# A hybrid layer's 32 experts: loop written out, routing stage rearranged, rows gathered in float32

## The edit

Five things. The three passes of the loop are written out on all engines. The gather takes `hn` and `gsel` as float32, one product instead of two float32r ones, and the split of `hn` on GpSimd is gone. The eight embedding products go from the routing stage into every third expert, through bank `b_gx`. In the routing stage the gates are spread first and copied by ScalarE, the start of the sums (`start_sums`) is ahead of the ranks, and the block list is made after expert 3 instead of ahead of expert 0. The transfer of the embedding's gate weights (`pgw`, 4.19 MB) goes from ahead of expert 4's weights to behind expert 28's, and the fourth slot is filled once `hn` is turned. The products that closed the sums run only where further blocks exist.

```diff
+EMB = [3 * k + 2 for k in range(KD)]
@@ fills
-        for f in [("pp", k) for k in range(KD - 1)] + [("rank", 0), ("pp", KD - 1)]:
-            section_one(f, "dve" if f[0] == "rank" else "act")
+        section("rank", "dve", 1)
+        section("gate", "act", 2)
         section("key", "dve", 2)
         section("xs", "act", 2)
-        section("gate", "dve", 2)
@@ transfers
                 if e == RING - 1:
-                    sp.wait_ge(acc_full, index[("pp", KD - 1)] + 1)
+                    sp.wait_ge(acc_full, index[("hn", 5)] + 1)
                 load_gu(e, slot(e), gu_landed[slot(e)])
                 load_d(e, slot(e), d_landed[slot(e)])
-            sp.wait_ge(hn_split, 6)
-            sp.wait_ge(gsel_ready, 1)
-            for j in range(2):
-                sp.dma_start(pgw[:, j, :, :], ...).then_inc(pgw_landed, 16)
-            with sp.Fori(0, E // RING - 1) as i:
-                for j in range(RING):
-                    ...
+            for e in range(RING, E):
+                sp.wait_ge(gu_full, e + 1 - RING)
+                load_gu(e, slot(e), gu_landed[slot(e)])
+                sp.wait_ge(y_full, e + 1 - RING)
+                load_d(e, slot(e), d_landed[slot(e)])
+                if e == E - GRP:
+                    sp.wait_ge(pp_taken, KD)
+                    sp.wait_ge(blk_done, 1)
+                    for j in range(2):
+                        sp.dma_start(pgw[:, j, :, :], ...).then_inc(pgw_landed, 16)
@@ TensorE
-            pe.wait_ge(wpp_landed, 16)
-            embeddings(range(KD - 1))
+            start_sums(xT).then_inc(sums_begun, 1)
             pe.wait_ge(m32_ready, 1)
             ...
             fill(("rank", 0), mms)
-            embeddings(range(KD - 1, KD))
@@ gather
                 for c, k in enumerate(ks):
                     for i in range(3):
-                        for q, part in enumerate((hn_hi, hn_lo)):
-                            last = pe.matmul(bk[:, c * width:(c + 1) * width], part[:, i, k * P:k * P + P], picks[:, i, 0:width],
-                                             start=(i == 0 and q == 0), stop=(i == 2 and q == 1))
+                        last = pe.matmul(bk[:, c * width:(c + 1) * width], hn[:, i, k * P:k * P + P], picks[:, i, 0:width],
+                                         start=(i == 0), stop=(i == 2))
@@ turn
                 gate_up(s, xb[...]).then_inc(gu_full, 1)
+                if e in EMB:
+                    k = EMB.index(e)
+                    pe.wait_ge(wpp_landed, 16)
+                    pe.wait_ge(xb_ready, e)
+                    for c in range(2):
+                        last = pe.matmul(b_gx[:, 0:T], wpp[:, c, k * P:k * P + P], pT[:, c, :], start=(c == 0), stop=(c == 1))
+                    last.then_inc(pp_full, 1)
                 ...
-                else:
-                    start_sums()
                 ...
+                    if e in EMB:
+                        pe.wait_ge(pp_taken, EMB.index(e) + 1)
                     b = 2 * (j % GRP)
                     gather(b_gx, (b, b + 1), gsel[:, 1 - parity], P).then_inc(gx_full, 1)
@@ after the routing
+            pe.wait_ge(gates_ready, 1)
+            spread("gate", 8)
             pe.wait_ge(keys_ready, 1)
             spread("key", 10)
-            pe.wait_ge(hn_split, 6)
+            moved(pe, ("hn", 5))
             pe.wait_ge(gsel_ready, 1)
             for b in range(2):
                 fill(("xs", b), ...)
-            spread("gate", 8)
             for e in range(GRP):
                 turn(e, e, 1, 1)
-                if e == 2:
+            for e in range(GRP, E):
+                turn(e, e, e // RING + 1, e // GRP + 1 if e < E - GRP else None)
+                if e == GRP:
                     pe.wait_ge(xb_ready, e + 1)
                     pe.wait_ge(blk_done, 1)
                     ...
-            with pe.Fori(0, (NG - 2) // 2) as i:
-                for j in range(2 * GRP):
-                    turn(...)
-            for e in range(E - GRP, E):
-                turn(e, GRP + e % RING, E // RING, None)
@@ ScalarE
-            for k in range(KD):
-                take(("pp", k), (ppr[:, k, :], wide(("pp", k))))
+            for q in range(2):
+                f = ("gate", q)
+                take(f, (sl[:, 2 + q, 0:TP], ...), (sl[:, 2 + q, TP:2 * TP]..., ...))
@@ ScalarE, turn
+                if e in EMB:
+                    act.wait_ge(pp_full, EMB.index(e) + 1)
+                    act.activation(ppr[:, EMB.index(e), :], b_gx[:, 0:T], ACT.Copy).then_inc(pp_taken, 1)
@@ GpSimd
-            for n in range(6):
-                ...
-                go(pool.tensor_copy(mine(hn_hi), a))
-                pool.tensor_tensor(mine(hn_lo), a, mine(hn_hi).bitcast(F32), ALU.subtract).then_inc(hn_split, 1)
@@ VectorE
-            for q in range(2):
-                f = ("gate", q)
-                ...
...
-            dve.sem_inc(blk_done, 1)
+            weights_for(0, 0)
+            for e in range(GRP):
+                turn(e, e, 0)
+            list_blocks()
+            for e in range(GRP, E - GRP):
+                turn(e, e, e // GRP)
```

More of the change, by code:

```diff
@@ L98, in hybrid_step @@
         eps = new("eps", [P, 1])
+        pT = new("pT", [P, 2, T])
         xT = new("xT", [P, KD, T])
@@ L196, in hybrid_step @@
         assert plan["ed3"][1] <= plan["wring"][1]
-        hn_lo = new("hn_lo", [P, 3, D], F32R)
+        hn = new("hn", [P, 3, D])
         pgw = new("pgw", [P, 2, KD, 512])
@@ L200, in hybrid_step @@
         sel = new("sel", [P, 2, 512])
-        sel_two = new("sel_two", [P, 512])
         xb = new("xb", [P, 2, KD, P])
[L203 to L235, removed]
         ios = new("ios", [P, P])
@@ L250, in hybrid_step @@
         wli = new("wli", [1, MAXB + 1], I32)
-        assert base[0] <= plan["hn_hi"][0], (base[0], plan["hn_hi"])
+        assert base[0] <= nc.sbuf_usable_end, base[0]
+        base[0] = plan["xT"][0]
+        sel_two = new("sel_two", [P, 512])
+        gsel = new("gsel", [P, 2, 3, P])
+        gs_one = new("gs_one", [P, 3, P])
+        yb = new("yb", [P, QC])
+        assert base[0] <= plan["xT"][1]
+        sq1 = at("sq1", [P, KD, T], plan["xq"][0])
+        wpp = at("wpp", [P, 2, D], plan["pgw"][0])
+        base[0] = plan["wpp"][1]
+        lg = new("lg", [P, 3, G + E])
+        r4 = new("r4", [P, 3, 4, G])
+        r8 = new("r8", [P, 3, 8, EG])
+        pick = new("pick", [P, 2, 3, E])
+        m32 = new("m32", [P, 3, E])
+        pos = new("pos", [P, 3, E])
+        tri = new("tri", [P, P])
+        io4 = new("io4", [P, G])
+        io8 = new("io8", [P, EG])
+        ioq = new("ioq", [P, GRP])
+        valid = new("valid", [P, 3])
+        lgT = at("lgT", [G + E, 3 * P], plan["pt"][0] + 64)
+        assert base[0] <= plan["lgT"][0] and plan["lgT"][1] <= min(plan["pt"][1], plan["pgw"][1])
+        ioe = new("ioe", [MAXB, JX, E])
+        ioj = new("ioj", [MAXB, JX, E])
+        cnt = new("cnt", [P, E])
+        assert base[0] <= plan["lgT"][0]
+        blk = new("blk", [MAXB, 4, JX, E])
+        assert base[0] <= plan["pgw"][1], base[0]
+        ppr = at("ppr", [P, KD, T], plan["ed3"][1])
         pg_hi = at("pg_hi", [P, 2, KD, 512], plan["egu0"][0], F32R)
@@ L259, in hybrid_step @@
         x4 = at("x4", [P, KD, T], plan["x_lo"][1])
-        sqm = at("sqm", [P, KD, T], plan["hn_lo"][0])
+        sqm = at("sqm", [P, KD, T], plan["hn"][0])
         assert plan["x4n"][1] <= plan["egu2"][0] and plan["x4"][1] <= plan["ed2"][1]
@@ L433, in hybrid_step @@
         sq1_ready = sem("sq1_ready"); gx_ready = sem("gx_ready"); lg_full = sem("lg_full"); lgT_ready = sem("lgT_ready"); rc_ready = sem("rc_ready")
-        hn_split = sem("hn_split"); pg_upper = sem("pg_upper"); pg_lower = sem("pg_lower"); x3_hi = sem("x3_hi"); x3_lo = sem("x3_lo"); x3_whole = sem("x3_whole"); pgw_landed = sem("pgw_landed")
+        pg_upper = sem("pg_upper"); pg_lower = sem("pg_lower"); x3_hi = sem("x3_hi"); x3_lo = sem("x3_lo"); x3_whole = sem("x3_whole"); pgw_landed = sem("pgw_landed")
         ss2_full = sem("ss2_full"); ss3_full = sem("ss3_full"); root2 = sem("root2"); pgs_ready = sem("pgs_ready")
         root3 = sem("root3"); gfin_landed = sem("gfin_landed"); y_rows = sem("y_rows"); x3_sq = sem("x3_sq"); x4_sq = sem("x4_sq")
-        sums_full = sem("sums_full"); keys_ready = sem("keys_ready"); scn_step = sem("scn_step"); sel_step = sem("sel_step"); kx_step = sem("kx_step")
+        sums_begun = sem("sums_begun"); x3_kept = sem("x3_kept"); sums_closed = sem("sums_closed"); pp_full = sem("pp_full"); pp_taken = sem("pp_taken")
+        gates_ready = sem("gates_ready"); keys_ready = sem("keys_ready"); scn_step = sem("scn_step"); sel_step = sem("sel_step"); kx_step = sem("kx_step")
         match_step = sem("match_step"); xb_step = sem("xb_step"); xb_keys = sem("xb_keys"); xb_gx = sem("xb_gx"); xb_sel = sem("xb_sel")
@@ L526, in _ @@
                 if e == RING - 1:
-                    sp.wait_ge(acc_full, index[("pp", KD - 1)] + 1)
```

(128 more changed lines are left out.)

8 lines of the change are left out of this document (removed).

## What the kernel has to compute

```python
def hierarchical_moe(h, w_rg, b_rg, w_re, b_re, w_gate, w_up, w_down):
    g_sel = argmax(h @ w_rg + b_rg)                  # one of 4 groups
    top_v, top_i = top_k(e_logits of that group, 2)  # two of its 8 experts
    top_w = softmax(top_v) * p_grp
    for e in range(32):
        he = silu(h @ w_gate[e]) * (h @ w_up[e])     # 1024 -> 256
        out += combine[:, e:e + 1] * (he @ w_down[e])
x = x + hierarchical_moe(rms_norm(x, g_ffn), ...)
x = x + sigmoid(rms_norm(x, g_ple) @ w_ple_gate) * (p @ w_ple_proj)
```

## Where the time went without the edit

| | before |
|---|---|
| median of three runs | 829.42 us |
| the profiled execution | 829.14 us |
| its span | 827.4 us |
| TensorE busy | 749.6 us (91%) |
| VectorE, ScalarE busy | 423.0 us (51%), 256.9 us (31%) |
| mean granted TensorE clock | 0.967 |
| transpose of line 901, expert 0, 4, 28, 31, starts at | 533.25, 563.67, 748.77, 771.68 us |
| distance of two such transposes inside a pass | 6.7 us |
| moved from 480 to 760 us | 106.49 MB |

### Profiler output for the unedited kernel

One profiled execution on the slowest core, in us unless ns is written; L12 is line 12 of the kernel. 1 busy time (PEld: TensorE's weight loads), 2 busy tenths in 40 slices (PEclk: granted clock), 3 DMA queues, 4 the chain that ended last, 5 costly groups with the idle time before them and its releaser, 6 DMA issues.

```text
span 827.4 us, 16407 instructions
## 1 busy us (share of the span) xinstructions
PE 749.6 (91%) x7028; PEld 632.0 (76%) x7028; DVE 423.0 (51%) x850; ACT 256.9 (31%) x473; POOL 79.4 (10%) x116
## 2 busy tenths in 40 slices
PE   6799999999899998999999986999978987997894
PEld 3699879787787787889999864777756765775783
DVE  3649623375463643974547445644532442556743
ACT  4452634233222323433434351111111110115343
POOL 3000030004012030010000142000000000000311
PEclk9999999999999999999999997999987998999897
DMA  9542424247146284445444139999998998996001
GB/s 276 152 144 65 121 89 142 63 136 260 51 154 216 66 266 139 164 160 154 153 153 153 51 139 387 405 418 417 418 419 336 408 421 324 418 419 244 2 1 63
DMA packets 72174, 177.22 MB, mean 214 GB/s; under 512 B 6356, under 2 KB 51764, under 8 KB 59813
## 3 DMA queue, kind: packets, MB, share of 16 engines
q1 hardware_dynamic: 66516, 155.99, 51.1%
q0 software_dynamic: 5584, 20.15, 7.1%
HBM read 165.15 MB, written 10.97 MB: 213 GB/s over the span
## 4 chain that ended last, share of the span: by engine, by line
PE 78%; DVE 9%; ACT 6%; issue 3%; DMA 3%; POOL 0%; DVEq 0%; SPq 0%; ACTq 0%
PE bank L580 10%; PE bank L581 10%; PE bank L582 10%; PE bank L895 7%; PE bank L885 6%; PE bank L923 4%; PE bank L926 4%; PE bank L908 4%; ACT w_hi L1073 2%; DVE w_lo L1534 2%; PE bank L743 2%; PE bank L673 2%; ACT pg_hi L1294 1%; PE bank L1021 1%; PE bank L901 1%
## 5 line engine op out<-in xcount | busy, mean ns | idle before, releaser
L1534 DVE TENSOR_TENSOR w_lo<-wring,w_hi 128x1024 fp32r<-128x1024 f32 x84 | 103.6, 1236 | 144.9 <-ACT w_hi L1073 144.7
L580 PE MATMUL bank<-h_hi,w_hi 128*128 128x320 f32 x448 | 142.9, 319 | 6.2 <-DVE h_lo L1522 5.2
L1073 ACT ACTIVATE w_hi<-wring 128x1024 fp32r<-128x1024 f32 x84 | 88.4, 1056 | 191.3 <-PE bank L582 191.3
L581 PE MATMUL bank<-h_lo,w_hi 128*128 128x320 f32 x448 | 139.9, 312 | 0.0
L582 PE MATMUL bank<-h_hi,w_lo 128*128 128x320 f32 x448 | 139.5, 311 | 0.0
L580 PEld LDWEIGHTS bank<-h_hi,w_hi 128*128 128x128 f32 x448 | 85.4, 191 | 18.0 <-issue 15.2
L895 PE MATMUL bank<-egu,xb 128*32 128x128 f32 x2048 | 71.6, 291 | 18.4 <-issue 16.9
L581 PEld LDWEIGHTS bank<-h_lo,w_hi 128*128 128x128 f32 x448 | 85.4, 191 | 0.2 <-issue 0.2
L582 PEld LDWEIGHTS bank<-h_hi,w_lo 128*128 128x128 f32 x448 | 85.2, 190 | 0.0
L895 PEld LDWEIGHTS bank<-egu,xb 128*32 128x32 f32 x2048 | 64.4, 115 | 25.7 <-issue 18.8
L1936 DVE TENSOR_TENSOR sg<-sg,bank 128x64 f32<-128x64 f32 x32 | 7.0, 220 | 77.0 <-ACT sg L1282 77.0
(11 more groups left out here) (406 smaller groups left out, 1361.1 us busy)
## 6 DMA issues: line engine op xcount, KB each, us to landing
wring<-in_w_in_dram SPq DMA_DIRECT2D x32, 1024.0 KB, 5.3
egu<-in_w_gate_dram SPq DMA_DIRECT2D x32, 1024.0 KB, 9.5
egu<-in_w_up_dram SPq DMA_DIRECT2D x32, 1024.0 KB, 11.6
ed<-in_w_down_dram SPq DMA_DIRECT2D x32, 1024.0 KB, 10.0
cbuf<-in_state_mlstm_C_dram POOLq DMA_DIRECT2D x8, 1024.0 KB, 7.9
out_dram<-cbuf POOLq DMA_DIRECT2D x8, 1024.0 KB, 4.9
wring<-in_w_sout_dram SPq DMA_DIRECT2D x4, 1024.0 KB, 5.2
wring<-in_w_a_dram SPq DMA_DIRECT2D x4, 1024.0 KB, 5.2
```

The source lines that it names most:

```text
L580: pe.matmul(bk[:, 0:T], w[:, k, 0, :], hi[:, k, 0:T], start=(k == 0), stop=False)
L581: pe.matmul(bk[:, 0:T], w[:, k, 0, :], lo[:, k, 0:T], start=False, stop=False)
L1073: last = act.activation(hi[:, :, c, :], w[:, :, c * P:c * P + P], ACT.Copy)
L1534: last = dve.tensor_tensor(lo[:, :, a], w[:, :, a], hi[:, :, c, :].bitcast(F32), ALU.subtract)
```

## Expected

TensorE's chain of waits, 6.7 us per expert, was taken to bound the expert stage. 829 - 16 - 23 + 9 + 11 = 810 us, or about 800 us with unchanged gather cost; put at 806 us, range 797 to 817.

## On the chip

Change in run time: -2.6%.

The changed kernel takes 808.11 us (median of four runs, 807.19 to 809.65) beside 830.17 us for the kernel before on the same chip: a ratio of 0.974 with a 95% interval of 0.971 to 0.977, so about 22 us less. The profiled execution has a span of 806.0 us against 827.4 us.

The account below looks back on a forecast made before the run.

Parts of the forecast that it names:

- The mechanism: Expert stage: TensorE's chain of waits bounds it at 6.7 us per expert; the ring runs down during passes, refills in gaps.
- Two gaps fall away, 23 us: Expert loop: two ends of passes vanish, each 5.24 and 2.71 us of "issue" plus slow products, about 11.6 us.
- The first expert starts 16 us earlier: Ahead of the experts: embedding products gone, gates' products forward, block list back; first transpose at about 517 instead of 533.25 us.
- Eight embedding products in the experts, 9 us: Expert stage: eight embedding products, 4 instructions of about 0.28 us each, add 9 us.
- The gather as float32 costs 0.4 us more per expert, 11 us: Gather in 28 experts: 12 instructions at 157 ns instead of 1.49 us for twelve, adding 11 us.
- The queue as a cap: End of expert stage: 106 MB at 419 GB/s end at about 741 us; last transpose not before 742, saving capped at 29.
- The other side, straight code that stalls under a full queue: Written-out experts: 2.71 us stall in every second expert, some 33 us more, about 839 us; slower was given 0.04.

## Looking back

### Why the prediction was right, and which of its steps were not

The forecast was 806 us with a range of 797 to 817 us; 808.1 us was measured. The mechanism held, and two of its terms were off in opposite directions, so that the closeness of the number is in part luck.

**Main cause.** The loop over experts 4 to 27 ran in three passes, and each of the two jumps back cost TensorE 11.4 to 12.3 us: 5.24 and 2.71 us of "issue" with half-pace products behind them. With nothing but the loop written out the kernel took 813.0 us against 828.0 us, 15 of the 22 us. With the loop back in the changed kernel the time was 828.4 us, no gain at all; but about 7 us of that are from embedding products and a block list that had to be moved for it, so the loop alone accounts for some 13 of those 20 us. The rest of the change brings the other 5 to 7 us. By the profiles 2.5 us of this are there at the last expert, though the first one starts 17 us earlier (the embedding products and the gather take 11 us of that back, the wait for transfers and its half-pace products the rest), and 2.7 us lie behind it, where the kernel with only its loop written out ran its last weighted sum at half pace (3.85 us instead of 2.22 us) and closed the sums by products of their own. Which of the other four parts of the change brings how much is not shown: no run takes them apart.

**Two gaps fall away, 23 us: right.** Where the loop of the kernel before was written out and 29 MB of down weights were left out of the queue, the way from expert 4 to 28 became 23.7 us shorter, and the kernel took 807.2 us. With all bytes expert 28 came 18.6 us earlier than before, with fewer bytes 24.8 us.

**The first expert starts 16 us earlier: the size right, in part by luck.** It was 17.3 us (533.25 to 516.0 us), and 18.6 to 19.5 us in three further kernels with the same routing stage. The forecast took VectorE's masks to be there at about 500 us and the first transpose 17 us behind them. But the masks came at 504.6 us in the kernel before and at 496.1 us in the changed one:

```profile
504.30 0.26 DVE L1862 TENSOR_TENSOR m<-m,valid 128x96 f32<-128x96 f32 x1
```

So of the 17.3 us 2.0 us are from an earlier end of the mixer in this execution, 6.4 us from faster operations of VectorE, which the forecast didn't have, 7.1 us from the ranks that no longer wait behind the embedding products, and only 1.8 us from what comes behind the ranks: there the block list is gone (5 us), but the 24 products that spread gates and keys took 6.93 us at half pace, against 3.89 us at the upper clock, in the profiled execution of the changed kernel without its later down weights. In the kernel before, VectorE's small operations were slow while GpSimd split `hn`:

```profile
491.38 1.28 POOL L1494 TENSOR_TENSOR hn_lo<-hn,hn_hi 128x512 fp32r<-128x512 f32 x1
```

```profile
491.39 0.17 DVE L1832 TENSOR_REDUCE r<-lg 128x3 f32<-128x12 f32 x1
491.59 1.10 DVE L1833 TENSOR_TENSOR r<-lg,r 128x12 f32<-128x12 f32 x1
492.72 0.52 DVE L1834 TENSOR_SCALAR r<-r 128x12 f32<-128x12 f32 x1
```

and in the changed kernel, without the split:

```profile
489.39 0.17 DVE L1825 TENSOR_REDUCE r<-lg 128x3 f32<-128x12 f32 x1
489.59 0.17 DVE L1826 TENSOR_TENSOR r<-lg,r 128x12 f32<-128x12 f32 x1
489.79 0.17 DVE L1827 TENSOR_SCALAR r<-r 128x12 f32<-128x12 f32 x1
```

The same operation on 12 elements takes 1.10 and 0.17 us. The reduction, before GpSimd's operation or beside it, takes 0.17 us in both. No run isolates this; it rests on the two traces. The Trainium skill, "SBUF — State Buffer", section "SBUF: two separate sides", says that VectorE and GpSimd share a pair of ports, which one of them holds for a whole instruction while the other waits, among others where VectorE has two inputs in SBUF and GpSimd reads SBUF. This trace agrees with it: the operation of 1.10 us ends at 492.69 us, GpSimd's beside it (491.38 us and 1.28 us) at 492.66 us.

**Eight embedding products in the experts, 9 us: right.** They take 1.27 us each, 10.2 us.

**The gather as float32 costs 0.4 us more per expert, 11 us: wrong.** This is the step that missed most. The price was taken from the products that spread gates and keys (157 ns an instruction). Twelve instructions of the gather take 1.53 us after 1.49 us before, 1.1 us over 28 experts. One float32 product is two instructions, as many as the two float32r products it replaces, and each takes nearly as long (128 and 124 ns). The spreading products have one column, repeated 128 times, as their weights, and they stayed slower in the changed kernel too: 162 ns at the upper clock, in the same execution without the later down weights. Why is open. The sum with 1.1 us for this term would have been 800 us.

**The queue as a cap: right in kind, too small in size.** The forecast let the queue bind only where the rest of the sum fell below 800 us, with the last transpose no earlier than 742 us. The transfers did run at 419 GB/s without a dip, and they ended near 743 us. The Trainium skill, "DMA: Bandwidth & Descriptors", section "Measured (HBM→SBUF, 128 partitions, SWDGE, issued from GpSimd)", gives 425 GB/s for a transfer of 16 MB by one core alone; the trace's 419 GB/s, in transfers of 1 and 2 MB one behind the other, is within 2% of it. But the last transpose came at 750.4 us, and the cap acted earlier. The embedding's gate weights, put behind expert 28's weights, held ScalarE 9.3 us and TensorE 6.5 us in expert 28. TensorE came out of it at half pace. The last four experts then took 25.6 us instead of 22.9 us. Together about 9 us were given back, which nearly cancels the 10 us by which the gather was overpriced: that is the luck in the number. When the down weights of experts 4 to 31 were not moved, the time fell to 801.9 us, and in the profiled execution (796.8 us, the fastest of four) the last transpose came at 738.9 us. With a jump back of 7 us put in before expert 20 the time rose by only 1 us, to 809.2 us (3 us by the ratios). Moving the embedding's gate weights two experts forward did not help, 811.6 us: the wait went to expert 27, and the last four experts' own chain of 23.5 us began 4 us later.

**The other side, straight code that stalls under a full queue: did not happen.** Between 560 and 700 us TensorE was busy all of the time (80.0 of 80 and 60.0 of 60 us). The price of 2.71 us had been put down to a loop's first pass, and that was a misreading: in the kernel before this "issue" stands only behind the two jumps back, at 621.54 and 687.67 us, and the first pass over experts 4 to 11 has none.

### What to carry to other kernels

Add up what a change saves on the bounding engine's chain, then ask what the second resource needs: bytes to move over the rate of its best stretch, and where the first wait for it will be. Here 3.15 MB per expert at 419 GB/s need 7.5 us and TensorE's turn 6.8 us, so a saving on TensorE counted in full only until the queue's lead was used up. A hardware loop with a long body (eight experts here) can cost more than 11 us for each jump back. With 128 columns, one float32 product in place of two float32r products was nearly free on TensorE (1.53 us for 1.49 us). Removing work from GpSimd can speed up VectorE next to it, as far as the two traces show, so look at the mean times of small VectorE operations in a stretch where both run.

### What the runs showed of the hardware

- A jump back to the start of a loop of eight experts took TensorE 12.3 and 11.6 us in the changed kernel with three passes put back, and 7 us in the one of two passes. Both show 5.2 to 5.3 us of "issue"; the slower ones have another 2.9 us of it inside the first products and run further products at half pace. What makes the difference is open.
- Straight code beside a queue at 419 GB/s left TensorE no gap from 560 to 700 us in the changed kernel. In the two kernels that are the kernel before, written out, 0.73 and 2.14 us of "issue" stand ahead of the closing products.
- Short waits for weights were followed by either clock. In the kernel before with only its loop written out, TensorE waited 0.54 and 0.51 us at 701 and 709 us and the granted clock stayed at 1.00; behind a wait of 1.92 us at 718 us the 64 products of gate and up took 3.58 us instead of 1.8, at a clock of 0.53. In the changed kernel the clock was 0.50 behind the wait of 6.5 us in expert 28, and they took 3.64 us.
- Issuing one 2 MB transfer held the queue's sequencer for 14.56 us while earlier transfers were under way. The first of 1 MB behind it took 5.46 us, the further ones 0.5 to 1.4 us, where 0.3 to 0.5 us are usual in the same kernel.
- Small VectorE operations with two inputs took up to 1.10 us instead of 0.17 us beside GpSimd's, one with a single input 0.52 us; a reduction stayed at 0.17 us.
